# The gated delta rule's triangular inverse in compact 32x32 blocks, with VectorE's row work ahead of the next coefficients

### What does this kernel compute?

```python
def _gdn_chunked(q, k, v, g, beta, s0):
    ...
    gc = jnp.cumsum(g, axis=-1)
    decay = jnp.exp(jnp.where(incl, gc[..., :, None] - gc[..., None, :], -jnp.inf))
    kb = k * beta[..., None]
    lower = jnp.where(strict, jnp.einsum('bnhid,bnhjd->bnhij', kb, k) * decay, 0.0)
    a_mat = lower + jnp.eye(C, dtype=f32)
    rhs = jnp.concatenate([v * beta[..., None], kb * jnp.exp(gc)[..., None]], axis=-1)
    sol = lax.linalg.triangular_solve(a_mat, rhs, left_side=True, lower=True, unit_diagonal=True)
    ...
    def step(S, xs):
        v_new = u_i - jnp.einsum('bhck,bhkv->bhcv', w_i, S)
        o_i = jnp.einsum('bhck,bhkv->bhcv', qd_i, S) + jnp.einsum('bhij,bhjv->bhiv', qk_i, v_new)
        S = S * gt_i[..., None, None] + jnp.einsum('bhck,bhcv->bhkv', kd_i, v_new)
        return S, o_i
```

### What was edited?

The 16-to-32 and 32-to-64 levels work on compact 32-row tiles `X32` (the block and its transpose side by side) in place of full 128x128 matrices. VectorE builds `X32` and the `coupling` blocks itself, so `expand` on GpSimd is gone, as are the transposes X1 and XT4. The copies into `X64` and into the full `Xt` are now ScalarE's. The exponentials' matmuls (`decays`) run two chunks ahead, in pieces between the levels. Key, query and attention-score products, and the `rs` products of the two layers, alternate between the two halves of rows. VectorE makes the rows R before `coefficients(n + 1)`.

```diff
-        Bm = [carve(u + 1024, 8, P) for u in U]
-        Xi = [carve(u + 2048, 8, P) for u in U]
+        X32 = [carve(u + 1024, 2, 8, 32) for u in U]
+        coupling = [carve(u + 1536, 8, 32) for u in U]
+        X64 = [carve(u + 2048, 8, 64) for u in U]
         Xt = [carve(u + 3072, 8, P) for u in U]
...
+            def in_turn(name, n, d, body):
+
+                outs = [open_bank((name, n, d, half)) for half in range(2)]
+                for h in range(8):
+                    o, sem = outs[h % 2]
+                    body(h, o[:, h // 2 * P:(h // 2 + 1) * P], sem if h >= 6 else None)
+
+            def decays(n, d, half):
+                pe.wait_ge(S("gm"), 2 * n + d + 1)
+                incl = K("upper_incl") if d == 0 else K("lower_incl")
+                o, sem = open_bank(("Et", n, d, half))
+                for i in range(4):
+                    mm(o[:, i * P:(i + 1) * P], gm[d][:, 4 * half + i, :], incl, sem=sem if i == 3 else None)
+
...
-                    two("KK", n, d, kk, True)
-
-            def first_level(n):
-
-                for d in range(2):
-                    pe.wait_ge(S("Bt4"), 2 * n + d + 1)
-                    moved(pe, ("X1", n, d, 0))
-                    moved(pe, ("X1", n, d, 1))
-                    o, sem = open_bank(("Y4", n, d))
-                    for h in range(8):
-                        mm(o[:, h * 64:(h + 1) * 64].rearrange("p (g s) -> p g s", s=16), Bm[d][:, h, :],
-                           changing(Xi[d], d, 4)[:, h, :, :], sem=sem if h == 7 else None)
+                    in_turn("KK", n, d, kk)
+
+            rows32 = [slice(32 * g, 32 * g + 32) for g in range(4)]
+
+            def first_level_in(n):
+
+                pe.wait_ge(S("X32"), 2 * n + 2)
+                outs = [open_bank(("Y4", n, d)) for d in range(2)]
+                for h in range(8):
+                    for d, (o, sem) in enumerate(outs):
+                        for g, r in enumerate(rows32):
+                            mm(o[r, h * 32:(h + 1) * 32], coupling[d][r, h, :], X32[d][r, 0, h, :],
+                               sem=sem if h == 7 and g == 3 else None)
+
+            def first_level_out(n):
+
                 for d in range(2):
                     moved(pe, ("Y4", n, d))
-                    o, sem = open_bank(("Z4", n, d))
-                    for h in range(8):
-                        mm(o[:, h * 64:(h + 1) * 64], Xt[d][:, h, :], Yl[d][:, h * 64:(h + 1) * 64],
-                           sem=sem if h == 7 else None)
+                outs = [open_bank(("Z4", n, d)) for d in range(2)]
+                for h in range(8):
+                    for d, (o, sem) in enumerate(outs):
+                        for g, r in enumerate(rows32):
+                            y = Yl[d][r, h * 32:(h + 1) * 32]
+                            mm(o[r, h * 32:(h + 1) * 32], X32[d][r, 1, h, :], y)
+                            mm(o[r, 256 + h * 32:256 + (h + 1) * 32], y, X32[d][r, 1, h, :],
+                               sem=sem if h == 7 and g == 3 else None)
+
...
+                if n == 0:
+                    key_products(0)
             for n in range(4):
-                for d in range(2):
-                    pe.wait_ge(S("X16"), 2 * n + d + 1)
-                    two("X1", n, d, lambda h, o, sem: tr(o, (Xi if d else Xt)[d][:, h, :], sem))
+                first_level_in(n)
                 if n < 3:
-                    decays(n + 1)
                     key_products(n + 1)
-                first_level(n)
-                coupled_blocks(n)
+                first_level_out(n)
                 state_products(n)
-                if n == 3:
-                    pe.wait_ge(S("na_ready"), 1)
-                    for t in range(4):
-                        o, sem = open_bank(("nakT", t))
-                        for p in range(4):
-                            tr(o[:, p * P:(p + 1) * P], nak[:, t, p * P:(p + 1) * P], sem if p == 3 else None)
-                    for t in range(2):
-                        o, sem = open_bank(("naqT", t))
-                        for p in range(4):
-                            tr(o[:, p * P:(p + 1) * P], naq[:, t, p * P:(p + 1) * P], sem if p == 3 else None)
-                second_level(n)
-                last_level(n)
+                second_level_in(n)
+                if n < 2:
+                    decays(n + 2, 0, 0)
+                else:
+                    query_products(n, 0)
+                second_level_out(n)
+                if n < 2:
+                    decays(n + 2, 0, 1)
+                else:
+                    query_products(n, 1)
+                last_level_in(n)
+                if n < 2:
+                    decays(n + 2, 1, 0)
+                    decays(n + 2, 1, 1)
+                elif n == 2:
+                    attention_keys((0, 1))
+                else:
+                    attention_keys((2, 3))
+                last_level_out(n)
+                if n < 2:
+                    scaled_keys(n + 2)
+                elif n == 3:
+                    attention_queries()
                 for d in range(2):
                     pe.wait_ge(S("R"), 2 * n + d + 1)
+                    pe.wait_ge(S("Xt_early"), 2 * n + d + 1)
...
             def na_scores(i):
+
                 t, h = divmod(i, 8)
-                r = slice(64 * (h % 2), 64 * (h % 2) + 64)
-                o, sem = open_bank(("nas", i))
-                mm(o.rearrange("p (t k) -> p t k", k=P), naqT[r, t, h // 2, :], nakT[r, :, h // 2, :], sem=sem)
+                outs = [open_bank(("nas", i + x)) for x in range(2)]
+                for k in range(0, 4, 2):
+                    for x, (o, sem) in enumerate(outs):
+                        r = slice(64 * x, 64 * x + 64)
+                        mm(o[:, k * P:(k + 2) * P].rearrange("p (t k) -> p t k", k=P), naqT[r, t, h // 2, :],
+                           nakT[r, k:k + 2, h // 2, :], sem=sem if k else None)
 
...
-            def expand(n):
-                for d in range(2):
-                    pool.wait_ge(S("Xc"), 2 * n + d + 1)
-                    if n:
-                        summed(pool, ("VN", n - 1, d))
-                    mul((Xi if d else Xt)[d].rearrange("p h (b c) -> p h b c", c=16),
-                        Xc[d].unsqueeze(2).to_broadcast([P, 8, 8, 16]),
-                        K("block").unsqueeze(1).unsqueeze(3).to_broadcast([P, 8, 8, 16])).then_inc(S("X16"), 1)
-                for d in range(2):
-                    for half in range(2):
-                        moved(pool, ("KK", n, d, half))
-                    if n:
-                        summed(pool, ("Y4", n - 1, d))
-                    lm = "level_f" if d == 0 else "level_b"
-                    mul(Bm[d], Lt[n % 2][d], K(lm).unsqueeze(1).to_broadcast([P, 8, P])).then_inc(S("Bt4"), 1)
-
...
+            def masked_decays(n):
+                for d in range(2):
+                    for half in range(2):
+                        moved(pool, ("KK", n, d, half))
+                    incl = K("upper_incl") if d == 0 else K("lower_incl")
+                    mul(Et[n % 2][d], Et[n % 2][d], incl.unsqueeze(1).to_broadcast([P, 8, P])).then_inc(S("Etm"), 1)
+
             scaled(0)
             scaled(1)
             moved(pool, "gc")
             decayed_keys(0)
-            expand(0)
-            for n in range(4):
-                if n < 2:
-                    scaled(n + 2)
-                for d in range(2):
-                    if ORDER[d][n] < 2:
-                        for half in range(2):
-                            moved(pool, ("KK", n, d, half))
-                        incl = K("upper_incl") if d == 0 else K("lower_incl")
-                        mul(Et[n % 2][d], Et[n % 2][d], incl.unsqueeze(1).to_broadcast([P, 8, P])).then_inc(S("Etm"), 1)
-                if n < 3:
-                    expand(n + 1)
-                if n < 2:
-                    decayed_keys(n + 1)
+            for d in range(2):
+                nc.gpsimd.memset(X64[d], 0.0).then_inc(S("zeros"), 1)
+                nc.gpsimd.memset(Xt[d], 0.0).then_inc(S("zeros"), 1)
+            scaled(2)
+            scaled(3)
+            decayed_keys(1)
+            masked_decays(2)
+            decayed_keys(2)
+            masked_decays(3)
...
+            def diagonal_to_64(n):
+                for d in range(2):
+                    moved(act, ("Z4", n, d))
+                    for r in (early32[d][d], late32[d][d]):
+                        copy(X64[d][r, :, within64(r)], X32[d][r, 0, :, :])
+
+            def diagonal(n, halves, sem):
+                for d in range(2):
+                    for r in halves(d):
+                        ins = copy(Xt[d][r, :, r], X32[d][r, 1, :, :])
+                    ins.then_inc(S(sem), 1)
+
+            def second_level_in(n):
+                for d in range(2):
+                    evacuate(("Y5", n, d), Yl[d][:, 256:512], lambda ps: ps[:, 0:256])
+
+            def second_level_out(n):
+                for d in range(2):
```

(92 more changed lines are left out.)

119 lines of the change are left out of this document (55 added, 64 removed).

### Where does the old version spend its time?

The page is one execution under the profiler, slowest core; times in us unless marked ns, Lnnn a source line. Parts: engine busy times, 40 slices in busy tenths (PEclk is TensorE's granted clock), DMA queues, the critical chain, the costliest instruction groups (busy, mean ns, idle before and its releaser), DMA issues.

```text
span 1841.3 us, 22717 instructions
## 1 busy us (share of the span) xinstructions
PE 1758.7 (96%) x9160; PEld 1425.5 (77%) x9160; DVE 1068.1 (58%) x1592; ACT 823.6 (45%) x1187; POOL 90.2 (5%) x61
## 2 busy tenths in 40 slices
PE   8999969899999999999989999999999999899998
PEld 2878859897646888788878888878887888788886
DVE  3688634664525555664586655565457546775555
ACT  3444534433414443464635444344444636354442
POOL 0000034432000000000000000000000000000000
PEclk9999987888999999999989999999999999899999
DMA  8332520001136555553435555565554534355553
GB/s 338 137 137 99 198 46 2 1 2 47 48 127 251 184 187 198 184 186 135 160 117 205 195 187 184 181 230 185 182 203 182 186 114 160 128 203 193 186 183 114
DMA packets 41239, 284.70 MB, mean 155 GB/s; under 512 B 4400, under 2 KB 6576, under 8 KB 7728
## 3 DMA queue, kind: packets, MB, share of 16 engines
q1 hardware_dynamic: 39120, 268.61, 40.6%
q0 software_dynamic: 2016, 14.65, 2.0%
HBM read 282.19 MB, written 1.05 MB: 154 GB/s over the span
## 4 chain that ended last, share of the span: by engine, by line
PE 88%; DVE 8%; ACT 2%; DMA 2%; issue 1%; SPq 0%; POOL 0%; DVEq 0%; ACTq 0%
PE psum L416 84%; PE psum L419 4%; DVE arena L1635 2%; DMA ring<-stream 1%; DVE ring_lo L1641 1%; DVE arena L1638 1%; DVE sblk L1635 1%; DMA arena<-stream 1%; DVE cst L1864 1%; ACT w_hi L1247 0%; DVE arena L2076 0%; ACT L1465 0%; DVE arena L1641 0%; DVE sblk L1704 0%; DVE cst L1641 0%
## 5 line engine op out<-in xcount | busy, mean ns | idle before, releaser
L1641 DVE TENSOR_TENSOR ring_lo<-ring,w_hi 128x1024 fp32r<-128x1024 f32 x416 | 489.1, 1222 | 244.1 <-ACT w_hi L1247 243.0
L1247 ACT ACTIVATE w_hi<-ring 128x1024 fp32r<-128x1024 f32 x416 | 415.6, 1053 | 327.7 <-DMA ring<-stream 255.7
L416 PE MATMUL psum<-w_hi,xT_hi 128*128 128x512 f32 (+1 forms) x1184 | 466.4, 394 | 12.8 <-DVE xT_lo L1641 12.1
L416 PE MATMUL psum<-w_hi,xT_lo 128*128 128x512 f32 (+1 forms) x1184 | 461.2, 390 | 0.0
L416 PE MATMUL psum<-ring_lo,xT_hi 128*128 128x512 f32 (+1 forms) x1184 | 461.1, 389 | 0.0
L416 PEld LDWEIGHTS psum<-w_hi,xT_hi 128*128 128x128 f32 x1184 | 224.8, 190 | 59.5 <-issue 14.8
L416 PEld LDWEIGHTS psum<-w_hi,xT_lo 128*128 128x128 f32 x1184 | 224.6, 190 | 46.6
L416 PEld LDWEIGHTS psum<-ring_lo,xT_hi 128*128 128x128 f32 x1184 | 224.8, 190 | 44.0
L1247 ACT ACTIVATE arena<-psum 128x512 f32<-128x512 f32 (+8 forms) x217 | 114.3, 558 | 240.9 <-PE psum L416 142.1
L416 PE MATMUL psum<-arena 128*128 128x64 f32 (+8 forms) x1608 | 181.3, 290 | 4.6 <-ACT arena L1247 2.3
L416 PEld LDWEIGHTS psum<-arena 128*128 128x128 f32 (+4 forms) x1608 | 158.9, 188 | 17.8 <-issue 10.2
(11 more groups left out here) (237 smaller groups left out, 1790.6 us busy)
## 6 DMA issues: line engine op xcount, KB each, us to landing
ring<-stream SPq DMA_DIRECT2D x249, 1024.0 KB, 4.8
arena<-ln_params POOLq DMA_DIRECT2D x6, 1024.0 KB, 6.5
arena<-par POOLq DMA_DIRECT2D x2, 1858.0 KB, 9.8
arena<-stream SPq DMA_DIRECT2D x3, 1024.0 KB, 6.9
ring<-rpb_bands SPq DMA_DIRECT2D x4, 512.0 KB, 6.2
cst<-const POOLq DMA_DIRECT2D x1, 1728.0 KB, 8.5
arena<-x_in POOLq DMA_DIRECT2D x1, 1024.0 KB, 12.5
arena<-ctx_in POOLq DMA_DIRECT2D x1, 1024.0 KB, 18.7
```

Source lines behind the costliest of these rows:

```text
L416: owe(nc.tensor.matmul(o, lhsT, rhs, start=first, stop=last), sem)
L1247: return A(o, i, ACT.Copy)
L1641: return V_.tensor_tensor(o, a, b, ALU.subtract)
```

### How fast was the old version?

| what | value |
|---|---|
| median of 3 runs | 1842.92 us (1833.29 to 1843.12) |
| the profiled execution | 1843.13 us, span 1841.3 us |
| TensorE busy | 1758.7 us (96%) |
| VectorE, ScalarE, GpSimd busy | 1068.1, 823.6, 90.2 us |
| chain that ended last | TensorE 88%, VectorE 8%, ScalarE 2%, DMA 2% |
| mean granted clock of TensorE | 0.961 |

### What happened to the run time?

New time over old: 0.9881, so faster.

The changed kernel takes 1817.87 us (median of 4 runs, 1817.14 to 1821.63) against 1842.81 us before: a ratio of 0.9881, 95% interval 0.9847 to 0.9916, some 25 us less. The interval leaves out 1, so the kernel is faster, by 1.2% where the forecast stood for 2.2%. Its profiled execution took 1817.37 us.

What follows compares the result with a forecast made beforehand. The prediction took a back-and-forth chain to bind the four delta-rule chunks. Savings of 22, 6 and 8 us less 8 us of costs (stage about 30), attention 8 and layers 2 made 40 off 1843: 1803 us, range 1783 to 1826.

Steps and rivals of the forecast that it cites:

- The stage is bound by a chain between TensorE and its partners, and what it saves reaches the end: Delta rule's four chunks, about 255 to 445 us: a back-and-forth chain with period 48.2 us binds; savings should reach the end.
- The first level and two sets of transposes, 10.5 us a chunk, give way to 384 instructions at 13 ns, net 5.5 us a chunk, 22 us in all: TensorE in each chunk: 10.5 us removed, 192 products of 32x32 cost about 5 us; net 5.5 us, 22 us in all.
- GpSimd no longer runs beside the state update, which saves 8 us: State update: 64x256 multiply took 2.02 us against 0.44 for neighbours; some 3 us saved in two or three chunks, 8 us.
- VectorE pays about 2 us a chunk for building the compact blocks, ScalarE's copies are partly on the chain, 8 us together: Cost in the four chunks: VectorE's block building, plus about eight short ScalarE copies a chunk; minus 8 us together.
- Alternating row halves saves 6 us in the key products: Key products of each chunk: alternating row halves should save about 1.5 us a chunk, 6 us.
- Attention gives 8 us: Attention: a head's ten matmul instructions take 1.89 us; pairing on two row halves saves about 0.5 us a head, 8 us.
- The two layers give 2 us: The two layers: about 2 us more saved.
- The way to the other side: TensorE at lower clock, ScalarE copies lengthening hand-overs, row halves not overlapping: stage grows some 15 us, ending 1858 us; slower 0.02.

### Why was the prediction right and where its sum failed?

The forecast was 1803 us, 40 us saved, in a range of 1783 to 1826. Measured were 1817.87 us, 25 us saved. The direction, and where the gain would lie, were right; the sum was 15 us too large.

The main cause of the gain is the stage of the four chunks, 19.1 us shorter (182.8 to 163.8 us), and in it TensorE's segment from its first instruction on a chunk's blocks to VectorE's first subtraction of the first level's result: 17.2 to 8.8 us in chunk 0, 14.8 to 10.9 in chunk 1 and 17.3 to 10.7 in chunk 2. In it compact 32x32 products replaced full 128x128 ones, the X1 transposes went, and the exponentials' products moved into TensorE's waits. That this segment lies on the chain was shown by issuing the first level's products twice: the segment grew by 12.9, 10.9 and 11.0 us in three chunks and the stage by 45.2 us in all, and the kernel took 1866.11 us. That compact products alone made the gain was not shown: with the exponentials put back in one piece, the segment took back 2.8 and 2.4 us in chunks 0 and 1, so they have a share in it.

- "The stage is bound by a chain between TensorE and its partners, and what it saves reaches the end": right. The span fell 25.7 us, of which 24.8 lie ahead of the dense layers.
- "The first level and two sets of transposes, 10.5 us a chunk, give way to 384 instructions at 13 ns, net 5.5 us a chunk, 22 us in all": the rate was right (the first 128 instructions in 1.93 us, 15 ns each, at half the clock), and with that the term is not far off. But gaps of about 2 us, in which TensorE waited for nothing that the profile shows, stood within the first level in chunks 1 to 3 (2.06, 1.89 and 1.99 us). The term can't be isolated from the exponentials in the measurement.
- "GpSimd no longer runs beside the state update, which saves 8 us": this is the step that failed. What goes was sized well: the state's multiplies fell from 2.02 to 0.42 us, and the four that had been stretched to 2.0 us or more make some 6.5 us. But GpSimd's other work was not gone; freed of the expansions it ran ahead and met the inversions, the blocks' building and the rows instead. With GpSimd's later instructions cut to one column the same 308 VectorE instructions were busy 104.7 us, not 120.2, the stage took 14.8 us less and the kernel 1804.57 us. The prediction counted the neighbours an engine leaves, and not the ones it gets. Even putting the expansions' cost back made nothing slower (1814.31 us): in chunk 0 TensorE waited 4.2 us for them, but they held GpSimd back until the inversion was over, and the blocks were ready 4.1 us sooner.
- "VectorE pays about 2 us a chunk for building the compact blocks, ScalarE's copies are partly on the chain, 8 us together": the building was sized well where GpSimd was idle (2.2 us in chunk 0, 279.25 to 281.49 us) and took 3.4 us in chunk 1 (310.96 to 314.32), where GpSimd worked beside it. That ScalarE's copies lengthened the chain is not seen: from the first subtraction to the last level chunk 0 has 8.4 us in both kernels, and chunk 1 8.2 us for 11.3.
- VectorE's new order was given no time of its own, and it cost a little. From chunk 2's finished blocks to its VN the changed kernel took 34.8 us. With the coefficients ahead of the rows, as before, it took 30.9 (median of the whole 1811.67 us), and with the query rows moved ahead of the coefficients as well 30.9 again (1807.32). In the changed kernel TensorE waits 5.76 us for the bank of the query rows; the two others have 1.43 and 0.85 us there, and 2.08 and 3.02 for 0.61 one step ahead. Some 2 us of the 3.9 are the order's by that. The rest lies in the first level and the key products, which are alike in all three: their first 160 instructions took 5.5 us in the changed kernel at a granted clock of 0.50, and 3.3 us in the others at 1.00. What else the two kernels gained can be the run's too; no run shows it to be the order's.
- "Alternating row halves saves 6 us in the key products": mis-sized. At full clock the sixteen key products of a chunk took 2.82 us in sequence and 2.06 in turn, 0.76 us a chunk or an estimated 3 us over four chunks. In chunks 1 and 2 the changed kernel ran them at a clock of 0.50, which cost more than that (5.5 us for 3.3 in the 160 instructions that they are part of). The stage without any alternation was 2.1 us longer, too little to tell from the run.
- "Attention gives 8 us": the stretch was 6.0 us shorter, but at a granted clock of 0.93 for 0.90. At 0.90 the same instructions took 118.9 us, which leaves 3.4 us. Two heads' scores side by side brought a head from 2.48 to 1.9 us, 9 us over sixteen, but then TensorE waited for VectorE and ScalarE (1.75 and 1.73 us in single rows). The alternation itself was not the reason: without it the stretch took 117.2 us, also at 0.90.
- "The two layers give 2 us": 0.9 us, and less than the same layers differ between the profiled executions (1271.1 to 1273.8 us).
- The way to the other side, a stage spent at the lower clock, came in part. Over the stage the granted clock was 0.79, before 0.82, but it was low in another place: before, 0.50 in chunk 0's last level and state update (302.11 to 318.80 us); after, 0.50 in the first products and the key products (281.54 to 285.50 and 314.37 to 320.30 us), each time behind a wait of TensorE for the blocks (18.76 and 3.21 us).

### What carries over to other kernels?

When work leaves an engine that shares something with another, look where its remaining work slides to: a queue that gets shorter runs earlier, and here it ran into the critical inversions. A wait that looks like waste can be what keeps two engines apart, so look for a place for GpSimd's remaining work beside instructions of VectorE that kept their time here, as the multiplies that read PSUM did; no run tried such a placement. When reordering one engine's list, look at every bank that another engine waits for, and not only at the one that the move was for. And before a difference of a few us between two runs is put down to an edit, compare the granted clock in the same instructions.

### What did the runs show of the hardware?

- VectorE's multiplies with both inputs in SBUF were stretched beside GpSimd's as if held until one of them ended: 0.19 to 1.79 us and 0.69 to 4.19 us. Shuffles (0.99 us) and multiplies that read PSUM (0.69 us) kept their time. A copy with one input in SBUF did not: 1.34 us beside GpSimd, 0.29 without.
- Products of 32x32 over four tiles in turn ran at 15 ns an instruction at a granted clock of 0.50. Second products that repeated each pair on its tile, eight instructions in a row for four, ran at 29 ns at that clock, where they had 15.
- The same 160 instructions (128 of 32x32 and 32 of the key products) took 5.53 us at a granted clock of 0.50 and 3.25 us at 1.00. Which of the two a chunk had differed between executions, and it moved the stage by several us.
- Two groups of 64-row products that follow each other in the queue overlap even without being interleaved: eight score instructions of 256 columns took 1.14 us in sequence and 1.13 us in turn, where two of 512 columns for a single head had taken 1.05 us (an estimate: the ten instructions of a head took 1.89 us, less eight of 105 ns).
- Long runs of small matmul instructions show gaps of about 2 us. In the changed kernel the three of them began at 322.01, 356.61 and 401.15 us, each 0.3 to 0.6 us after a packet of 16 KB of instructions had started to move (321.46, 356.14 and 400.80 us). That points to instruction supply; no run varied it.
